# VectorE's attention operations in another order: clamp, older weights, plus one, woven step, product, sum

**Profiler page.** The page is one execution under the profiler, slowest core; times in us unless marked ns, Lnnn a source line. Parts: engine busy times, 40 slices in busy tenths (PEclk is TensorE's granted clock), DMA queues, the critical chain, the costliest instruction groups (busy, mean ns, idle before and its releaser), DMA issues.

```text
span 2414.2 us, 39850 instructions; the slowest of 8 cores (2397.9 to 2414.2 us)
## 1 busy us (share of the span) xinstructions
PE 1983.7 (82%) x10590; PEld 798.3 (33%) x10590; DVE 1855.5 (77%) x2940; ACT 1759.7 (73%) x2455; POOL 188.3 (8%) x314
## 2 busy tenths in 40 slices
PE   3668999999957777799986779999687999945895
PEld 1334444444422322233331223333222333312453
DVE  2569998999828898898779898978898997764312
ACT  2568898888728878888876899888688998832321
POOL 2112222222230000000000000000000000000000
PEclk9889999999976799799998989999898999968898
DMA  7975669765569958532333422333332223045332
GB/s 149 194 161 191 215 192 249 229 196 167 164 195 218 134 146 195 142 114 101 112 107 110 161 88 90 105 108 107 116 122 82 103 79 136 23 156 173 119 145 83
DMA packets 113911, 342.67 MB, mean 142 GB/s; under 512 B 31792, under 2 KB 37952, under 8 KB 96928
## 3 DMA queue, kind: packets, MB, share of 16 engines
q1 hardware_dynamic: 92464, 252.13, 32.2%
q0 software_dynamic: 21232, 87.99, 17.1%
HBM read 299.94 MB, written 100.16 MB: 166 GB/s over the span
## 4 chain that ended last, share of the span: by engine, by line
PE 47%; DVE 25%; issue 11%; DMA 8%; ACT 7%; DVEq 1%; POOL 1%; SPq 0%; ACTq 0%; POOLq 0%
PE psum L1278 10%; PE psum L1263 5%; DVE sb_ww L1110 5%; ACT sb_ee L1062 4%; PE psum L658 4%; DVE sb_ee L1095 4%; PE psum L378 4%; PE psum L408 3%; DVE sb_ee L1089 3%; PE psum L450 3%; PE psum L1002 3%; DVE sb_fb L1092 2%; PE psum L1052 2%; PE psum L1026 2%; PE psum L648 2%
## 5 line engine op out<-in xcount | busy, mean ns | idle before, releaser
L1062 ACT ACTIVATE sb_ee<-psum 128x1024 bf16<-128x1024 f32 (+3 forms) x650 | 589.1, 907 | 30.0 <-PE psum L1006 26.4
L1075 ACT ACTIVATE sb_lb<-sb_pp 128x1024 bf16<-128x1024 bf16 (+3 forms) x325 | 306.5, 943 | 114.5 <-DVE sb_pp L1100 109.6
L1002 PE MATMUL psum<-sb_qt,sb_kv 64*128 64x512 bf16 (+3 forms) x1280 | 243.3, 374 | 160.9 <-ACT sb_ee L1062 135.5
L1083 ACT ACTIVATE sb_ab<-psum 128x1024 bf16<-128x1024 f32 (+3 forms) x325 | 294.5, 906 | 30.1 <-PE psum L1016 28.7
L1110 DVE TENSOR_TENSOR sb_ww<-sb_ee,sb_ab 128x2048 bf16<-128x2048 bf16 x229 | 279.4, 1220 | 12.4 <-ACT sb_ab L1083 9.5
L1089 DVE TENSOR_SCALAR sb_ee<-sb_ee 128x2048 bf16<-128x2048 bf16 (+3 forms) x325 | 198.3, 610 | 84.8 <-ACT sb_ee L1062 84.0
L1100 DVE TENSOR_TENSOR sb_pp<-sb_ee 128x1024 bf16<-128x1024 bf16 (+3 forms) x325 | 199.4, 613 | 35.9 <-DVE sb_ee L1095 2.8
L1095 DVE TENSOR_TENSOR sb_ee<-sb_fb,sb_ee 128x1024 bf16<-128x1024 bf16 (+3 forms) x325 | 199.4, 614 | 34.6 <-DVE sb_fb L1092 0.9
L1052 PE MATMUL psum<-sb_ww,sb_kv 128*64 128x512 bf16 (+3 forms) x1280 | 194.7, 386 | 37.5 <-DVE sb_ww L1110 21.1
L1002 PEld LDWEIGHTS psum<-sb_qt,sb_kv 64*128 64x128 bf16 x1280 | 69.9, 94 | 425.1 <-issue 423.2
L1016 PE MATMUL psum<-sb_lb,sb_ntri 128*128 128x512 bf16 (+3 forms) x650 | 193.7, 383 | 0.2
(11 more groups left out here) (198 smaller groups left out, 2859.7 us busy)
## 6 DMA issues: line engine op xcount, KB each, us to landing
sb_wsa<-WP_d SPq DMA_DIRECT2D x60, 1024.0 KB, 5.2
sb_kv<-KV_d SPq DMA_DIRECT2D x160, 256.0 KB, 2.7
sb_xin<-xT SPq DMA_DIRECT2D x32, 1024.0 KB, 7.0
sb_wgt<-WG_d SPq DMA_DIRECT2D x40, 512.0 KB, 9.5
WP_d<-wp POOLq DMA_DIRECT2D x20, 1024.0 KB, 14.9
sb_wst<-WP_d SPq DMA_DIRECT2D x20, 1024.0 KB, 6.0
G_d<-sb_gst POOLq DMA_DIRECT2D x32, 512.0 KB, 5.9
sb_gina<-G_d SPq DMA_DIRECT2D x24, 512.0 KB, 4.9
```

The lines of the kernel that those rows point to most:

```text
L1002: ins = T.matmul(ZZ[g][:, h2, lo:512], lhsT=kv[i % NK][hb:hb + 64, 0, k0:k0 + 255:2], rhs=qt[M % 2][hb:hb + 64, hp, lo:512], start=True, s ...
L1062: A.activation(out=ee[n % NE][:, g, :, lo:512], in_=ZZ[g][:, :, lo:512], func=AF.Exp).then_inc(a_e.h, a_e.up((n, g)))
L1075: A.activation(out=lb[n % 3][:, :, lo:512], in_=pp[n % 2][:, :, lo:512], func=AF.Ln, bias=1.0).then_inc(a_l.h, a_l.up(n))
L1083: A.activation(out=ab[n % 2][:, :, lo:512], in_=XX[:, :, lo:512], func=AF.Exp).then_inc(a_x.h, a_x.up(n))
```

**Starting point.**

| what | before |
|---|---|
| time, median of three runs (lowest to highest) | 2597.23 us (2454.26 to 2634.32) |
| profiled execution: its time, its span | 2415.51 us, 2414.2 us |
| attention, first to last clamp (line 1089) | 719.7 to 2130.6 us |
| DVE, ACT, PE busy in the whole span | 1855.5, 1759.7, 1983.7 us |
| idle before DVE's clamp, for e of ACT (line 1089) | 84.0 us |
| idle before ACT's logarithm, for DVE's sum (line 1075) | 109.6 us |
| one unit with a woven u step near 1504 us, clamp to clamp | 4.47 us |
| same place, start of ACT's logarithm to end of the next unit's e1 | 4.29 us |
| three units with woven d steps near 1575 us: two starts of PE's scores apart | 4.22 us |

**Reference program.**

```python
z = jnp.einsum("bqhd,bkhd->bhqk", q, k) * (HEAD_DIM ** -0.5)
log_keep = jnp.where(causal, jax.nn.log_sigmoid(-z), 0.0)
rev = lax.cumsum(log_keep, axis=3, reverse=True)
after = jnp.concatenate([rev[..., 1:], jnp.zeros_like(rev[..., :1])], axis=-1)
w = jnp.where(causal, jnp.exp(jax.nn.log_sigmoid(z) + after), 0.0)
o = jnp.einsum("bhqk,bkhd->bqhd", w, v)
```

**Patch.** The four operations of dve_pair are split into three functions and the order in a unit n is changed. Before: woven steps, output copy, weights of unit n-3, clamp, plus one, product, sum of unit n. Now: clamp of n, weights of n-3, plus one of n, woven steps, output copy, product and sum of n. No operation, size, buffer or wait is added or taken away, and the other engines' programs stay as they are.

```diff
-        def dve_pair(n):
+        def dve_clamp(n):
             lo = first_column(n)
             e = ee[n % NE]
             V.wait_ge(a_e.h, a_e.at((n, 1)))
             V.tensor_scalar(out=e[:, :, :, lo:512], in0=e[:, :, :, lo:512], scalar1=CLAMP, scalar2=None,
                             op0=ALU.min).then_inc(v_c.h, v_c.up(n))
+
+        def dve_one_more(n):
+            lo = first_column(n)
             V.wait_ge(v_c.h, v_c.at(n))
-            V.tensor_scalar(out=fb[:, :, lo:512], in0=e[:, 0, :, lo:512], scalar1=1.0, scalar2=None,
+            V.tensor_scalar(out=fb[:, :, lo:512], in0=ee[n % NE][:, 0, :, lo:512], scalar1=1.0, scalar2=None,
                             op0=ALU.add).then_inc(v_f.h, v_f.up(n))
+
+        def dve_pair(n):
+            lo = first_column(n)
+            e = ee[n % NE]
             V.wait_ge(v_f.h, v_f.at(n))
...
         def dve_attention():
             for n in range(NU + 8):
+                if n < NU:
+                    dve_clamp(n)
+                if 0 <= n - 3 < NU:
+                    dve_weights(n - 3)
+                if n < NU:
+                    dve_one_more(n)
                 if n - 1 in slots and slots[n - 1][1][0] in ("y", "z", "n", "s3"):
                     dve_post(B, *slots[n - 1])
...
                 if 0 <= n - 5 < NU:
                     dve_output(n - 5)
-                if 0 <= n - 3 < NU:
-                    dve_weights(n - 3)
                 if n < NU:
                     dve_pair(n)
```

**Effect.** New time over old: 1.0326, so slower.

The kernel after the change takes 1.0326 times the time of the kernel before, 95% interval 1.0300 to 1.0353. Its median is 2500.38 us (2492.53 to 2654.65, 5 runs), that of before, with two further runs, 2541.09 us (2416.48 to 2634.32, 5 runs). The two medians stand the other way round because some runs on all eight cores are disturbed; the ratio leaves those out. The profiled executions took 2492.53 us after and 2415.51 us before.

The account below looks back on a forecast made before the run. VectorE was taken to set the pace of most units with a woven step. Gains of 8, 15 and 5 us, less 3 to 7 in d units, gave net 22 of 2415 us; median 2575 us, range 2420 to 2620.

Parts of the forecast that it names:

- The path from e1's end to its logarithm: From e1's end through clamp, weights, woven step and sum to the logarithm's start: forecast 4.5 us.
- a loop through it over two units: That path plus ScalarE's 4.29 us from logarithm to e1 two units on: u or x unit about 4.4 us, 0.07 less.
- 8 us (u and x): Gain forecast over the 114 u and x units together: 8 us.
- 5 us (n): Gain forecast over the 24 n units together: 5 us.
- Breaking a dependence: Between neighbouring VectorE operations: worth about 0.18 us each; two broken in a unit with a VectorE step, 0.35 us.
- The y and z units: 48 units where ScalarE does no step of its own: 0.3 us gain stays in each, 15 us together.
- The d units: 72 units of d steps at TensorE's pace: lose 3 to 7 us, with a longer chain after ScalarE's PSUM bank wait.
- The rival for slower: Late e1 holds back weights; logarithm waits some 0.25 us more in each of 325 units, 80 us; slower chance 0.15.

**Why the prediction was wrong.**

It said 1% faster and gave slower a chance of 0.15; the kernel is 3.3% slower. In the sum by unit, medians of the eight cores, attention grew by 77.7 us.

- **The main cause, and the step that failed: the copy of the output was left out.** The prediction counted only what stands between e1 (ACT's second exponential of a unit) and DVE's sum. The change also put the copy of an output behind the clamp, and so behind the wait for e1 of the newest unit. A run here is the chain of units of one pair of heads, and PE's first product with V of the next run waits for that copy; PE's later work feeds ACT's next exponentials. On the slowest core PE waited 44.7 us for these copies, up to 5.1 us at a time, where it had waited 12.6 us. At the 16 changes of run the unit took 6.9 us on average where it took 4.1, 44.4 us in all of the 77.7. With the copy alone put back to the front the kernel took 1.0131 times the time of before instead of 1.0326. With the copy alone moved late in the old order it took 1.0142.
- **A stall of PE cost more than its length.** At one change of run PE's wait grew from 0.65 to 3.81 us, and the eight matmuls that followed took 3.44 instead of 1.90 us, at a granted clock of 0.54 (near 1.2 GHz) where it had been 1.00 (2.4 GHz). The two make up the 4.7 us by which that unit grew. That the slow matmuls come of the clock shows with the copy alone moved late in the old order: at one change of run PE waited 3.00 us on every core, and the eight matmuls behind it took 1.90 us on a core that kept 1.00, and 3.38 us on one at 0.55. The Trainium skill, "TensorE: Matmul & The Clock Gate", Part 1: The HAM clock gate, says that "the default state is throttled, and activity releases the throttle". The trace of the first of these stalls agrees: 1.00 over most of the wait, and 0.54 over the matmuls behind it.
- **Woven steps (pieces of the projections and the feed-forward part, one to a unit): a shorter loop was overlooked.** The path from e1's end to its logarithm was right, 4.5 us forecast and 4.47 measured. The prediction closed a loop through it over two units and got about 4.4 us for a u unit. The chain that binds at full size is closed within one unit: e1, clamp, weights, plus one, woven step, the ReLU that needs the woven step's buffer, next e1, 4.53 us against 4.47 before. The ReLU waited for the woven step 62 times, and never before the change. The n units have the same loop through two steps on each engine, 5.97 against 5.32. With the weights alone put back ahead of the clamp u and n units at full size fell to 4.27 and 5.13 us, so the loss there needs weights and step both behind the clamp. Instead of gains of 8 us (u and x) and 5 us (n), u lost 14.2 and n 10.0. Only 3.5 us of the u loss lies in the 68 units at full size; 10.8 lie in the 19 with 256 queries or fewer. The first x step and the first sum of squares of each pass, for which PE waits for DVE's result of the same unit, lost 21.2 us in six units. With woven steps and copy both at the front again, and the weights left between clamp and plus one, the kernel took 0.9952 times the time of before, interval 0.9926 to 0.9977.
- **What was right.** Breaking a dependence was put at 0.18 us; where DVE ran end to end one broken dependence took the unit from 4.47 to 4.27 us, 0.20. The y and z units were to give 15 us and gave 18.5.
- **What was right by luck.** The d units were to lose 3 to 7 us, by a longer chain behind ACT's wait for their PSUM bank, and lost 3.8, changes of run apart. But the 58 at full size lost only 0.2 us together, and most of the loss is one unit right behind a change of run: 3.15 us before and 6.11 after, 6.07 with the copy alone moved late in the old order, 3.61 with the copy alone put back. It is the copy's loss once more.
- **The rival for slower had the right size and, in the main, the wrong way.** It named 80 us through a later logarithm. The idle time before the logarithm fell, from 114.5 to 87.4 us, and with the weights between clamp and sum, but steps and copy in front, the kernel was no slower than before. In that order the weights' new place still cost 6.4 us in the 19 narrow u units, against a gain of 11.8 us in the 68 at full size. That the rival's sum was near the measured one is chance.

Not settled is through which wait the weights cost time in the narrow u units, why the six units of x0 and s1 (the first x steps and sums of squares) still take 4 us more in all with the steps in front, or what more than the clamp's wait makes y units shorter with the steps behind (12.5 us in 24) than with them in front (5.1 us). None was tried by itself.

**What to carry to other kernels.**

Before an operation is moved behind another in an in-order engine, look at what the other waits for, and then at who waits for the moved one: every reader outside the engine inherits the wait. Rare operations count too, when another engine stands for them; 16 copies of 0.68 us made more than half of this loss. A loop must be followed through every buffer that is handed back; here the one that closes within a single unit bound, and not the one over two units. Breaking dependences pays only if the operation put in between is wanted by nobody soon: in units of full size the weights were such, the woven steps and the copy were not.

**What the runs showed of the hardware.**

- An operation of VectorE that waits for its neighbour's result started 0.10 us after that one's end, one that doesn't 0.08 us before it, so that the dependence cost 0.18 us behind 128x2048 and 128x1024 operations in bf16 alike; behind a clamp of 0.69 us the weights started after 0.61 us, plus one after 0.80. The Trainium skill, "VectorE: DVE Perf Modes", The DRAIN you can't avoid, tells of a chain of copies in which a semaphore after each "costs nothing extra". In the traces here the wait of an operation for the one just before it did cost time, 0.18 us, and the measurement decides.
- After a stall of PE of 3 to 4 us the granted clock fell in most of the cases read, but not in all. Behind a wait of 3.81 us eight 128x512 matmuls took 3.44 us at 0.54; behind one of 3.00 us they took 3.38 us at 0.55 on one core and 1.90 us at 1.00 on another.
